# Expert weights in transfers of two ring slots, four neighbouring rows per partition

## The diff under test

An expert's weights come in six transfers of 2 MB in place of twelve of 1 MB. Each fills two neighbouring slots and brings 512 rows of a matrix, four neighbouring rows (16 KB) in each partition. TensorE waits once for two chunks, on the semaphore of the first slot; SyncE waits until both slots are used. The column step of `tile_columns` goes from two to four. So that a pair never wraps around the ring's end, the count of the chunks ahead of the experts goes from 41 to 42: one slot is left out once, and the last chunk of the modulation counts for two.

```diff
-AT_MOE = AT_MODG2 + 4
+AT_MOE = AT_MODG2 + 4 + 1
...
         def tile_columns(ap, k):
 
-            return ap[:, 2 * P * (k // 2):2 * P * (k // 2 + 1)].rearrange("p (n o) -> p o n", o=2)[:, k % 2, :]
+            return ap[:, 4 * P * (k // 4):4 * P * (k // 4 + 1)].rearrange("p (n o) -> p o n", o=4)[:, k % 4, :]
...
-        def chunk_loads(cidx, e):
-
-            return ((AT_MOE + cidx) // RING + 1 + e) * 16
+        def pair_loads(cidx, e):
+
+            first = (AT_MOE - 1 - expert_slot(cidx)) // RING + 1
+            return (first + 1 + e) * 16
...
             load_mod(MODS[5])
-            assert n == AT_MOE
+            assert n == AT_MOE - 1
 
             def load_expert(e, count):
 
-                for cidx in range(RING):
+                for cidx in range(0, RING, 2):
                     w = (w_gate, w_up, w_down)[cidx // 4]
-                    sp.wait_ge(chunks_used, used(cidx - RING, count))
-                    sp.dma_start(ring[:, expert_slot(cidx), :].rearrange("p (k n) -> p k n", k=2),
-                                 w[0, bass.ds(e, 1), 256 * (cidx % 4):256 * (cidx % 4 + 1), :]
-                                 .rearrange("a (p k) n -> p (a k) n", p=P)).then_inc(slot_loaded[expert_slot(cidx)], 16)
-
+                    s = expert_slot(cidx)
+                    sp.wait_ge(chunks_used, used(cidx + 1 - RING, count))
+                    sp.dma_start(ring[:, s:s + 2, :].rearrange("p s (k n) -> p (s k) n", k=2),
+                                 w[0, bass.ds(e, 1), 256 * (cidx % 4):256 * (cidx % 4 + 2), :]
+                                 .rearrange("a (p k) n -> p (a k) n", p=P)).then_inc(slot_loaded[s], 16)
...
-                    ins.then_inc(chunks_used, 1)
+                    ins.then_inc(chunks_used, 2 if at + r == AT_MOE - 2 else 1)
...
                     if tokens is not None and r % 2 == 0:
                         pe.wait_ge(ev("xe_ready"), tokens + r // 2)
-                    pe.wait_ge(slot_loaded[expert_slot(cidx)], chunk_loads(cidx, count))
+                    if r % 2 == 0:
+                        pe.wait_ge(slot_loaded[expert_slot(cidx)], pair_loads(cidx, count))
```

## The computation

```python
def swiglu_expert(xb, wg, bg, wu, bu, wd, bd):
    gate = jnp.minimum(xb @ wg + bg, SWIGLU_LIMIT)
    up = jnp.clip(xb @ wu + bu, -SWIGLU_LIMIT, SWIGLU_LIMIT)
    glu = gate * jax.nn.sigmoid(SWIGLU_ALPHA * gate)
    return ((up + 1.0) * glu) @ wd + bd

def routed_moe(h, wr, br, wg, bg, wu, bu, wd, bd):
    ...
    logits = (hf @ wr + br).astype(jnp.float32)
    top_v, top_i = lax.top_k(logits, TOP_K)
    gates = jax.nn.softmax(top_v, axis=-1)
    ...
    def run_block(args):
        tok, w, e = args
        y = swiglu_expert(hf[tok], wg[e], bg[e], wu[e], bu[e], wd[e], bd[e])
        return y.astype(jnp.float32) * w[:, None]
    ...
```

## The kernel as it stood

| | before |
|---|---|
| median of three runs | 1215.39 us |
| the profiled execution, its time | 1213.85 us |
| the profiled execution, its span | 1212.0 us |
| TensorE busy (weight loads apart) | 1109.5 us, 92% |
| VectorE, ScalarE, GpSimd busy | 237.5, 164.6, 19.9 us |
| queue of the weights (q1), packets and share of 16 engines | 82928, 90.9% |
| read from HBM | 453.36 MB |
| mean granted TensorE clock | 0.984 |

### Its profile

One profiled execution on the slowest core, in us unless ns is written; L12 is line 12 of the kernel. 1 busy time (PEld: TensorE's weight loads), 2 busy tenths in 40 slices (PEclk: granted clock), 3 DMA queues, 4 the chain that ended last, 5 costly groups with the idle time before them and its releaser, 6 DMA issues.

```text
span 1212.0 us, 14045 instructions
## 1 busy us (share of the span) xinstructions
PE 1109.5 (92%) x5486; PEld 481.0 (40%) x5486; DVE 237.5 (20%) x472; ACT 164.6 (14%) x289; POOL 19.9 (2%) x39
## 2 busy tenths in 40 slices
PE   6599999999999999999999999989898989898985
PEld 1288975453333433232323232323232323232322
DVE  1325574321101010101010111111111111111112
ACT  1122423110101101010101010101010101010102
POOL 2100000000000000000000000000000000000000
PEclk9699999999999999999999999999999999999997
DMA  9994439649999999999999999999999999999992
GB/s 316 328 361 146 149 113 401 251 204 422 423 421 423 421 423 421 423 421 422 422 422 422 422 422 421 423 421 423 420 424 420 424 420 424 420 423 420 423 421 103
DMA packets 86025, 455.36 MB, mean 376 GB/s; under 512 B 7983, under 2 KB 21315, under 8 KB 36726
## 3 DMA queue, kind: packets, MB, share of 16 engines
q1 hardware_dynamic: 82928, 446.73, 90.9%
q0 software_dynamic: 2080, 6.98, 1.7%
q10 hardware_dynamic: 998, 1.39, 0.5%
HBM read 453.36 MB, written 1.70 MB: 375 GB/s over the span
## 4 chain that ended last, share of the span: by engine, by line
DMA 55%; PE 25%; SPq 2%; DVE 2%; issue 1%; ACT 1%; DVEq 0%
DMA ring<-in_w_up 55%; PE bank L1471 16%; PE bank L1338 2%; PE bank L1433 2%; SPq L368 2%; PE bank L1482 1%; PE bank L1133 1%; PE bank L1456 1%; PE bank L1140 0%; ACT k_pool L633 0%; PE bank L1411 0%; PE bank L1374 0%; DVE xres L943 0%; DVE xres L1094 0%; PE bank L1307 0%
## 5 line engine op out<-in xcount | busy, mean ns | idle before, releaser
L1471 PE MATMUL bank<-ring,colsT 128*64 128x512 f32 x2048 | 466.8, 598 | 47.1 <-DMA ring<-in_w_up 33.0
L1471 PEld LDWEIGHTS bank<-ring,colsT 128*64 128x64 f32 x2048 | 136.5, 136 | 373.6 <-issue 226.5
L1471 PE MATMUL bank<-ring,k_pool 128*64 128x512 f32 x1024 | 226.8, 595 | 14.9 <-ACT k_pool L633 14.9
L1471 PEld LDWEIGHTS bank<-ring,k_pool 128*64 128x64 f32 x1024 | 70.7, 137 | 149.6 <-issue 127.9
L1016 DVE TENSOR_SCALAR k_pool<-bank 128x512 f32<-128x512 f32 x32 | 22.1, 692 | 539.6 <-PE bank L1471 539.6
L1433 PEld LDWEIGHTS bank<-keyT,rows 128*128 128x128 f32 x544 | 66.7, 196 | 26.2 <-issue 25.1
L1433 PE MATMUL bank<-keyT,rows 128*128 128x128 f32 x544 | 73.1, 288 | 0.3 <-ACT colsT L619 0.3
L1020 DVE TENSOR_SCALAR k_pool<-bank 128x512 f32<-128x512 f32 x32 | 22.1, 692 | 234.0 <-PE bank L1471 234.0
L1482 PE MATMUL bank<-d_pool,colsT 64*128 64x512 f32 x264 | 65.6, 615 | 0.0
L629 ACT ACTIVATE k_pool<-k_pool 128x512 f32<-128x512 f32 x32 | 20.2, 630 | 244.0 <-DVE k_pool L1016 244.0
L1183 PE MATMUL bank<-colsT,ring 128*128 128x256 f32 x224 | 51.1, 389 | 0.8 <-DVE colsT L731 0.8
(11 more groups left out here) (295 smaller groups left out, 533.8 us busy)
## 6 DMA issues: line engine op xcount, KB each, us to landing
ring<-in_w_gate SPq DMA_DIRECT2D x128, 1024.0 KB, 24.4
ring<-in_w_up SPq DMA_DIRECT2D x128, 1024.0 KB, 26.3
ring<-in_w_down SPq DMA_DIRECT2D x128, 1024.0 KB, 24.3
ring<-in_w_mod SPq DMA_DIRECT2D x24, 1024.0 KB, 11.1
ring<-in_w_in SPq DMA_DIRECT2D x13, 1024.0 KB, 13.4
ring<-in_w_out SPq DMA_DIRECT2D x4, 1024.0 KB, 7.7
k_pool<-in_const_masks POOLq DMA_DIRECT2D x1, 1024.0 KB, 8.0
g<-in_b_mod POOLq DMA_DIRECT2D x2, 512.0 KB, 12.1
```

What stands on the lines that cost most here:

```text
L1471: ins = mm(bank[CAP * half:CAP * (half + 1), :], lhsT(2 * r + kk), w[:, kk, 512 * half:512 * (half + 1)], start=m == 2 and r == 0 and kk = ...
```

## Timing with the edit

Run time stayed within half a per cent, down by 0.37%.

The kernel took 1210.68 us (median of six runs, 1208.02 to 1211.7) against 1215.56 us for the kernel before in runs beside it. The ratio is 0.9963, with a 95% interval of 0.9945 to 0.9982: faster by 0.4%, less than half of what was forecast. The profiled execution has a span of 1209.0 us against 1212.0.

The account below looks back on a forecast made before the run. The prediction took the stream of weights to bound the expert loop, with TensorE not far behind. From 1215.4 us it took 14 for larger pieces and added 2.9 for the hand-over: about 1204 us, range 1198 to 1215.

Parts of the forecast that it names:

- The sum: Whole kernel: 1215.4 us, less 14 us from larger pieces, plus 2.9 us of loss, giving about 1204 us.
- The wider column stride: Gather and transposes: the larger step falls on weight loads off the binding path, 196 ns each at present; no cost counted.
- coarser hand-over: Expert loop's ends: first slots freed 1.85 us later, a product waiting for two chunks at the end, 1 us.
- price of a piece: Expert weight stream: 9.4 ns per piece and engine; 16 KB pieces give 428 GB/s, 14 us less over 372 chunks.
- strongest way to the other side: TensorE: gather reads over four floats at half speed, transposes doubled too, TensorE becomes the bound near 1235 us; slower 0.13.
- the slack inside the loop: Expert loop, 500 to 1000 us: TensorE idles 32.6 us for weights, 6.5%; DMA gains up to about that show.

## Review

### Why the prediction was wrong

- **The sum missed by one term.** Forecast: 1204 us, range 1198 to 1215. Measured: 1210.68 us, inside the range, but with less than half of the forecast gain. The step that failed was this one, which the sum counted as nothing: "The wider column stride in the gather and the transposes goes to weight loads off the binding path; at the present stride one takes 196 ns". The gather's weight loads, which read every fourth float of a row in place of every second, took 328 ns instead of 196, a gather of 16 matmuls 4.00 us instead of 2.15; and two gathers ahead of the expert loop and two at its end are on the binding path. They cost 3.7 us ahead of the stream of weights and 2.4 us behind it. **That is the main cause of the small gain:** with the same large transfers and every gather over adjacent floats the kernel took 1204.05 us, and with the step of four put alone into the kernel before it took 1220.47 us against 1215.02 for the kernel before in the runs beside it. By the traces, from the first gather to the closing matmuls, the terms are 13.6 us less for the larger pieces, 3.4 us more for the coarser hand-over and 6.1 us more for the gathers: 4.1 us less in all. The medians moved by 4.9 us, which the scatter of the runs (1208.02 to 1211.7) doesn't tell from that.
- **The price of a piece was right.** A piece is one contiguous run of a transfer. Forecast from input-projection chunks of 1 KB pieces: 9.4 ns a piece and engine, 428 GB/s with 16 KB, 14 us less. Measured: 428 GB/s, and the stream from the first refill to the last up product 908.33 us, against 921.91 us with the same 2 MB transfers in pieces of 8 KB, 13.6 us less. That run kept the rate of 422 GB/s, so halving the transfers and their semaphore writes did nothing for it. The Trainium skill, page "DMA: Bandwidth & Descriptors", section "Anatomy of one DMA — SWDGE (gpsimd) path", which is on transfers that GpSimd issues, calls the semaphore write essentially free on trn2; the run here with half as many such writes, on SyncE's queue, agrees (422 GB/s in both).
- **The coarser hand-over was about right.** With 2 MB transfers a slot is refilled only when its neighbour is used too, and a product waits for two chunks at once. Forecast 2.9 us (1.85 at the start, 1 at the end). The 2 MB transfers in pieces of 8 KB show 1.7 us at the first refill and 1.7 us more in the stream, which ends in a wait for two chunks: 3.4 us.
- **The strongest way to the other side was half right.** This rival, a slower kernel, had the gather at half speed, which is nearly what came (64.0 us in 500 us of the loop, from 34.4), with the transposes doubled too and TensorE as the bound near 1235 us. The transposes did not change (209 ns a load, 208 before). And TensorE's turn of 58.04 us (two experts) stayed under the stream's 58.7 us, so the gathers inside the loop filled a wait (32.6 us down to 0.3) and cost no time. That was by a margin of 0.7 us a turn, which the forecast had not worked out, and to that extent luck: with all gathers but the two ahead of the loop made cheap again, 59 us of work, the kernel took 1208.8 us, 1.9 us less by the medians, and 2.7 us less by the trace, all of it in the tail.
- **What the forecast could have seen.** It took the slack inside the loop as the measure for the gather's price, and never asked where gathers stand outside it. The timeline of the kernel before shows four: two between the routing and the first product, when the ring is full and the stream stands still, and two behind the last up product. Ahead of the stream what they grow by is added to the time one for one; behind it, less the 1.25 us for which TensorE had stood idle before the closing matmuls.
- The Trainium skill, page "SBUF — State Buffer", section "Door 1: The DMA port swizzle", says that SBUF is read in lines of 16 bytes and that full bandwidth needs at least two hits in a line. The gather's loads agree: 191 ns over adjacent floats, 196 ns over every second (two in a line), 328 ns over every fourth (one in a line). The same section of the Trainium skill also counts four float32 as a free stride; for these loads it was not, and the measurement decides. The transposes, whose input has the step of four too, kept their 209 ns, and what sets them apart stays open.

### What to carry to other kernels

Where a stream of transfers is the bound, the cost of each piece can be read from another stage of the same kernel with smaller pieces; here the forecast for larger ones was good to half a microsecond in 14. But a layout chosen for the transfer is paid by whoever reads it: price the new access pattern of each reader, and look for its instances ahead of and behind the stream, where no wait covers them. When two bounds nearly coincide, read the moment at which the last data lands, not the share of the chain; here the gain that is left is at the two ends (storing the tokens' rows in permuted order, so that the gather reads adjacent floats, was not tried).

### What the runs showed of the hardware

- In the gather a float32 weight load of 128 x 128 took 191 ns from adjacent floats, 196 ns from every second, 328 ns from every fourth. The transposes, whose input got the same step, kept their loads at 209 ns.
- One price of 9.4 ns for a piece on its engine, worked out from 1 and 8 KB (348 and 422 GB/s), also gives the rate measured at 16 KB (428 GB/s). Half as many transfers, each twice as large, with the same pieces of 8 KB left the rate where it was (422 GB/s).
